# Latent attention: rows of 256 and 384 keys in steps of four heads, an earlier bias table, and one division in four on VectorE

**Trace summary.** One profiled execution on the slowest core, in us unless ns is written; L12 is line 12 of the kernel. 1 busy time (PEld: TensorE's weight loads), 2 busy tenths in 40 slices (PEclk: granted clock), 3 DMA queues, 4 the chain that ended last, 5 costly groups with the idle time before them and its releaser, 6 DMA issues.

```text
span 1795.7 us, 21904 instructions
## 1 busy us (share of the span) xinstructions
PE 1782.0 (99%) x8577; PEld 1457.1 (81%) x8577; DVE 1273.8 (71%) x1680; ACT 812.4 (45%) x1072; POOL 303.9 (17%) x244
## 2 busy tenths in 40 slices
PE   9999999999999999999999999999999999999998
PEld 7888888888877668888888879888888888888887
DVE  7896868686889865767686888766456555846757
ACT  6753534343444863444343455566323343323324
POOL 0004000000055864000000041111012311011012
PEclk9999999999999999999999999999999999999999
DMA  6333352444234003452525232222332324431512
GB/s 236 94 118 114 74 187 73 138 121 114 66 101 150 15 1 118 135 170 48 171 56 172 41 113 71 71 71 71 110 104 81 105 82 141 141 118 48 176 59 76
DMA packets 153350, 186.39 MB, mean 104 GB/s; under 512 B 8704, under 2 KB 121472, under 8 KB 153248
## 3 DMA queue, kind: packets, MB, share of 16 engines
q1 hardware_dynamic: 144800, 165.86, 28.4%
q0 software_dynamic: 7760, 18.35, 5.0%
q10 hardware_dynamic: 688, 0.79, 0.1%
HBM read 182.71 MB, written 2.14 MB: 103 GB/s over the span
## 4 chain that ended last, share of the span: by engine, by line
PE 86%; DVE 8%; ACT 3%; issue 2%; POOL 1%; DMA 0%; SPq 0%; DVEq 0%; ACTq 0%; POOLq 0%
PE bank L1030 27%; PE bank L1032 26%; PE bank L1031 26%; PE bank L1251 1%; PE bank L1066 1%; DVE work L2507 1%; PE bank L1277 1%; DVE t L2504 1%; DVE wlo L2103 1%; DVE XC L2200 1%; PE bank L1385 1%; ACT whi L1508 1%; DVE work L2482 1%; PE bank L1402 1%; PE bank L1255 1%
## 5 line engine op out<-in xcount | busy, mean ns | idle before, releaser
L1030 PE MATMUL bank<-Ahi,whi 128*128 128x512 f32 (+1 forms) x1400 | 547.8, 391 | 1.0 <-DVE wlo L2129 0.9
L1032 PE MATMUL bank<-Ahi,wlo 128*128 128x512 f32 (+1 forms) x1400 | 543.3, 388 | 0.0
L1031 PE MATMUL bank<-Alo,whi 128*128 128x512 f32 (+1 forms) x1400 | 543.1, 388 | 0.0
L2103 DVE TENSOR_TENSOR wlo<-stage,whi 128x2048 fp32r<-128x2048 f32 (+1 forms) x133 | 305.5, 2297 | 174.9 <-ACT whi L1508 174.8
L1508 ACT ACTIVATE whi<-stage 128x2048 fp32r<-128x2048 f32 (+1 forms) x139 | 262.5, 1889 | 189.4 <-PE bank L1032 157.1
L1030 PEld LDWEIGHTS bank<-Ahi,whi 128*128 128x128 f32 x1400 | 262.2, 187 | 61.3 <-issue 6.6
L1032 PEld LDWEIGHTS bank<-Ahi,wlo 128*128 128x128 f32 x1400 | 262.2, 187 | 54.5
L1031 PEld LDWEIGHTS bank<-Alo,whi 128*128 128x128 f32 x1400 | 262.3, 187 | 54.2 <-issue 1.2
L1030 PE MATMUL bank<-whi,Hh 128*128 128x512 f32 x602 | 234.8, 390 | 0.0
L1031 PE MATMUL bank<-wlo,Hh 128*128 128x512 f32 x602 | 234.2, 389 | 0.0
L1032 PE MATMUL bank<-whi,Hl 128*128 128x512 f32 x602 | 234.2, 389 | 0.0
(11 more groups left out here) (364 smaller groups left out, 2490.4 us busy)
## 6 DMA issues: line engine op xcount, KB each, us to landing
stage<-in_mlp_w_up SPq DMA_DIRECT2D x32, 1024.0 KB, 5.4
stage<-in_w_in SPq DMA_DIRECT2D x22, 1024.0 KB, 5.0
stage<-in_w_ffn_in SPq DMA_DIRECT2D x22, 1024.0 KB, 4.9
quad<-in_mlp_w_down SPq DMA_DIRECT2D x16, 1024.0 KB, 7.1
stage<-in_mlp_w_down SPq DMA_DIRECT2D x16, 1024.0 KB, 5.3
quad<-in_mlp_w_down POOLq DMA_DIRECT2D x8, 1024.0 KB, 8.8
stage<-in_rec_w_in SPq DMA_DIRECT2D x6, 1024.0 KB, 5.1
stage<-in_att_w_in SPq DMA_DIRECT2D x6, 1024.0 KB, 5.1
```

Source lines behind the costliest of these rows:

```text
L1030: e.matmul(ps, hi, rh, start=first, stop=False, skip_group_check=onto)
L1031: e.matmul(ps, hi, rl, start=False, stop=False, skip_group_check=onto)
L1032: return e.matmul(ps, lo, rh, start=False, stop=last, skip_group_check=onto)
L2103: e.tensor_tensor(lo_of(u)[:, 0:nk, 0:n], source(u), f32(hi_of(u)[:, 0:nk, 0:n]), ALU.subtract).then_inc(s_lo[slot_of[u]], 1)
```

**Timings so far.**

| what | value |
|---|---|
| time, median of 3 (lowest to highest) | 1796.82 us (1796.36 to 1796.99) |
| profiled execution, its time / its span | 1796.9 us / 1795.7 us |
| busy, share of the span | PE 99%, DVE 71%, ACT 45%, POOL 17% |
| chain that ended last, by engine | PE 86%, DVE 8%, ACT 3% |
| granted TensorE clock | full speed throughout |
| block 2 (384 keys), 8 steps of two heads | 617.57 to 638.82 us, 21.25 us |
| block 3 (512 keys), second and third step of four heads | 645.27 and 651.63 us start, 6.4 us each |
| first score of block 1 on VectorE (L2482) | 2.92 us of the chain, beside a GpSimd subtraction of 4.59 us (L801) |

**Task.**

```python
def dsa_mixer(h, w_in, kv_norm_g, w_uk, w_uv, w_o, rel_bias):   # S = 512, 16 heads, latent 128, top 128 keys
    q, c, qi, ki, wi = jnp.split(h @ w_in, ATT_IN_SPLITS, axis=-1)
    c = rms_norm(c, kv_norm_g)
    q_lat = jnp.einsum('bshd,hdc->bshc', q, w_uk) * ATT_SCALE
    def block(args):                                            # 128 queries
        q_lat_b, qi_b, wi_b, pos_b = args
        dots = jax.nn.relu(jnp.einsum('bqhd,bsd->bqhs', qi_b, ki))
        score = jnp.einsum('bqh,bqhs->bqs', wi_b, dots)
        score = jnp.where(causal[None], score, -jnp.inf)
        _, idx = lax.top_k(score, topk)
        c_sel = jax.vmap(lambda cb, ib: cb[ib])(c, idx)
        bias = jnp.moveaxis(rel_bias[t5_bucket(dist)], -1, 2)
        logits = jnp.einsum('bqhc,bqkc->bqhk', q_lat_b, c_sel) + bias
        p = jax.nn.softmax(logits, axis=-1)
        return jnp.einsum('bqhk,bqkc->bqhc', p, c_sel)
    ...
    o = jnp.einsum('bshc,hcv->bshv', o_lat, w_uv).reshape(B, S, H_ATT * D_V)
    return o @ w_o
```

**Modification.** Blocks 1 and 2 go by steps of four heads as block 3 did. In those, step t gathers the pair t - 3, whose transposes were copied during the step before, and the pair t - 2, whose transposes are made and copied within this step. Every fourth division of block 2 moves from GpSimd to VectorE. Three rounds of the search leave the projections, and steps 2 to 7 (block 0) make two halves each instead of one; in blocks 1 and 2 a step of four heads makes two, behind its first and third tile. The two matmuls of the bias table, and their copies on ScalarE, stand ahead of the second group of dots. GpSimd's first subtraction for the query weights waits for the third score of block 1.

```diff
-    ring.add(*dot_groups[1], ("gv", 0), ("gv", 1))
+    ring.add(("gv", 0), ("gv", 1), *dot_groups[1])
...
-    for t in range(24):
+    for t in range(8):
         ring.add(("s", 2 * t), ("s", 2 * t + 1))
...
-    for t in range(24, 32, 2):
+    for t in range(8, 32, 2):
         ring.add(*[("s", 2 * t + x) for x in range(4)])
         ring.add(*[("t", 2 * t - 4 + x) for x in range(4)])
...
     def scaled_by_dve(i):
 
-        return tiles[i][0] == 3 and i % 4 == 3
+        return tiles[i][0] >= 2 and i % 4 == 3
...
         e.tensor_tensor(cvar[:, :], cT[:, :], cT[:, :], ALU.mult).then_inc(s_csq, 1)
+        e.wait_ge(*scored((1, 3)))
         lo(("q", 0))
...
-        dots_of(dot_groups[1])
         e.wait_ge(s_oh, 32)
         for i in range(2):
             ps = begin(("gv", i))
             e.matmul(ps[0:16, 0:320], rb[:, :], oh[:, i * 320:(i + 1) * 320], start=True, stop=True).then_inc(*ring.put(("gv", i)))
+        dots_of(dot_groups[1])
...
-        for t in range(24):
+        for t in range(8):
             logits(t)
             if t < 8:
                 values_of(t // 2, t % 2)
...
             if t >= 4:
-                for pair_ in gathers(t):
-                    gather(pair_)
-        for t in range(24, 32, 2):
+                gather(t - 4)
+        for t in range(8, 32, 2):
             logits(t, 4)
             for i in range(2 * t - 4, 2 * t):
                 turn_p(i)
+            if t == 8:
+                gather(4)
             gather(t - 3)
             gather(t - 2)
...
-        weighted(dot_groups[1])
-        hi(u_of["q", 0] + 1)
         for i in range(2):
             e.wait_ge(*ring.full(("gv", i)))
             e.activation(gv[:, i * 320:(i + 1) * 320], ring.bank(("gv", i))[0:16, 0:320], ACT.Copy).then_inc(*ring.take(("gv", i)))
+        weighted(dot_groups[1])
+        hi(u_of["q", 0] + 1)
...
-        for t in range(24, 32, 2):
+        for t in range(8, 32, 2):
             for x in (0, 1):
                 exponent(2 * t + 2 * x)
                 exponent(2 * t + 2 * x + 1)
                 for i in (2 * t - 4 + 2 * x, 2 * t - 3 + 2 * x):
                     if not by_dve(i):
                         copy_pT(i)
-            if t in (26, 30):
+            if t in (10, 14, 18, 22, 26, 30):
                 copy_out_hi((t - 3) // 4)
...
-            for _ in range(2 * (4, 4, 7, 8, 4, 3, 2, 2)[m]):
+            for _ in range(2 * (4, 4, 7, 8, 4, 2, 1, 1)[m]):
                 next(search)
...
-        for t in range(24):
+        for t in range(8):
             soften(2 * t)
             if t:
                 over_sum(2 * t - 1)
-            if 2 <= t <= 21:
+            if t >= 2:
                 next(search)
             soften(2 * t + 1)
+            if t >= 2:
+                next(search)
             over_sum(2 * t)
             if t < 8 and t % 2 == 1:
                 copy_values(t // 2)
-            if t in (8, 12, 16, 20, 23):
-                out_lo((t + 1) // 4 - 2)
+        for t in range(8, 32, 2):
+            for x in range(4):
+                soften(2 * t + x)
+                if x or t == 8:
+                    over_sum(2 * t + x - 1)
+                if t < 22 and x % 2 == 0:
+                    next(search)
+                if by_dve(2 * t - 4 + x):
+                    copy_pT(2 * t - 4 + x)
+            over_sum(2 * t + 3)
+            if scaled_by_dve(2 * t + 3):
+                scale_p(2 * t + 3)
+            if t in (8, 12, 16, 20, 24, 26, 30):
+                out_lo({26: 5, 30: 6}.get(t, t // 4 - 2))
...
-        for t in range(24, 32, 2):
-            for x in range(4):
-                soften(2 * t + x)
-                if x or t == 24:
-                    over_sum(2 * t + x - 1)
-                if by_dve(2 * t - 4 + x):
-                    copy_pT(2 * t - 4 + x)
-            over_sum(2 * t + 3)
-            scale_p(2 * t + 3)
-            if t in (26, 30):
-                out_lo((t - 6) // 4)
```

More of the change, by code:

```diff
@@ L658, in pT_read @@
         return i - 7 if i < 32 else 2 * i - 38 if i < 36 else i - 3
-    def gathers(t):
-        return [t - 4] if t < 19 else [15, 16] if t == 19 else [t - 3]
     def scaled_by_dve(i):
-        return tiles[i][0] == 3 and i % 4 == 3
+        return tiles[i][0] >= 2 and i % 4 == 3
     def by_dve(i):
@@ L1259, in turn_p @@
             if scaled_by_dve(i):
-                e.wait_ge(s_pd, (i - 48) // 4 + 1)
+                e.wait_ge(s_pd, (i - 32) // 4 + 1)
             else:
-                e.wait_ge(s_p, i + 1 - max(i - 47, 0) // 4)
+                e.wait_ge(s_p, i + 1 - max(i - 31, 0) // 4)
             transposes(("t", i), [p_of(i)[:, k * 128:(k + 1) * 128] for k in range(j + 1)])
@@ L1797, in scalar_program @@
                 copy_pT(2 * t - 3)
-            if t in (7, 11, 15, 19, 22):
-                copy_out_hi(t // 4 - 1)
-        for t in range(24, 32, 2):
+            if t == 7:
+                copy_out_hi(0)
+        for t in range(8, 32, 2):
             for x in (0, 1):
```

**Predicted.** TensorE was taken to set the end, with attention steps tied to other engines. Block 1 plus 3.2, block 2 plus 1.8, block 0 plus 1.5, front minus 1.7, block 3 minus 0.6: plus 4.2, 1801.0 us, range 1791.5 to 1805.5.

**Outcome.** Run time stayed within half a per cent, up by 0.32%.

The changed kernel takes 1802.56 us (median; 1802.26 to 1803.76) against 1796.82 us: 1.0032 times the kernel before, 95% interval [1.0023, 1.0041]. It is 5.7 us slower.

What follows compares the result with a forecast made beforehand.

Steps and rivals of the forecast that it cites:

- A step of four in block 1: Block 1's merged steps: a chain within each makes 4.7 us against 3.9, plus 3.2 us over four steps.
- Block 2: plus 1.8 us: Block 2's merged steps: about 5.9 us against 5.3, except in the step without search; plus 1.8 us.
- Block 0: plus 1.5 us: Block 0: six more search halves of 0.68 us no longer fit on VectorE; plus 1.5 us.
- Before the steps: minus 1.7 us: Ahead of attention: moved search and GpSimd subtraction free VectorE by several us, but TensorE is nearly full; minus 1.7 us.
- Start of block 3: minus 0.6 us: Where block 3 begins: a short wait for GpSimd is lost; minus 0.6 us.
- The strongest other side: Attention steps stay TensorE-bound; start-ups (3 us), front (1.7) and block 3's wait (0.6) count: 1791.5 us; faster had 0.25.
- saved start-ups: Merged attention steps: fewer, longer TensorE batches save 0.4 us per merged pair of steps, 3 us over eight.

**Why the forecast of plus 4.2 us was right, and which of its terms were not.**

The forecast was 1801.0 us, slower by 4.2; measured are 1802.56 us, slower by 5.7. The main cause is the one forecast: the steps of four heads. With the steps of two put back, and the divisions of block 2 back on GpSimd, the kernel took 1795.46 us, 7.1 us less than with the whole change. The terms of the sum fared less well than their total, and part of its nearness is luck: block 3's start came out about 2.0 us worse than forecast and block 1 0.7, against 1.1 better before the steps and 0.5 in block 0.

- **A step of four in block 1 is set by a chain within it, about 4.7 us instead of 3.9 per four heads.** Right. The last two steps measured 4.66 and 4.67 us. The chain of waits goes from the penalty matmul over half a search round on VectorE (0.61 us), the second tile's exponential and two copies on ScalarE (0.55 us) to the gather. Moving the search halves one tile later, with the same work, took 3.0 us off the time. The block as a whole grew by 3.93 us, not 3.2, since its first two steps are longer, 5.11 and 5.07 us. Both lose it at their logits, which take 1.95 and 1.53 us instead of 1.13. In the first, the chain has VectorE's last copy of the values (0.60 us) ahead of the last tile's logits. In the second, the second tile takes the PSUM bank of the first step's last tile, which VectorE had softened only at 605.63 us; that this is the whole of it was read from the trace and not tried.
- **A part was left out: the banks.** TensorE's longest waits in these stages were not for the copies (1.8 us in seven waits) but, ahead of them, for the second tile's `soften` to free a PSUM bank for the last transpose (3.6 us in seven). Both waits hang on the same second tile, so the length of the step came out as forecast.
- **Block 2: plus 1.8 us, from steps of 5.9 us instead of 5.3, except the one without search.** Right in sum: 23.06 us against 21.25. The steps took 5.52, 6.05, 5.95 and 5.54 us against 4.60, 5.70, 5.47 and 5.48 for the same heads before; the fourth, without search, is hardly longer, as forecast, and half of the growth lies in the first.
- **Block 0: plus 1.5 us for six more search halves.** Measured 0.98, too large by 0.5.
- **Before the steps: minus 1.7 us, from the search taken out and from the GpSimd subtraction kept off VectorE's first score, with TensorE "nearly full there".** The size was 2.8 us, and the second reason fell as far as VectorE goes. With the bias table and the GpSimd wait alone, three scores took 1.66 us instead of 4.09. But a later VectorE instruction with two inputs in SBUF met the subtraction instead (1.65 us instead of 0.74), and VectorE then waited 2.4 us for TensorE and ScalarE, 1.9 more than before. The Trainium skill ("SBUF — State Buffer", section "Who interferes with whom") says that a VectorE instruction with two SBUF inputs contends with a GpSimd instruction that reads SBUF; the trace agrees, 2.92 us for the first score beside the subtraction and about 0.5 without. What these two edits did give was time on TensorE: it came to the product behind the last scaling of the queries 1.6 us sooner, and then stood 2.49 us for that scaling instead of 0.58, and the steps started 0.33 us later than before. The search rounds moved out of the projections bring that scaling forward, from 584.47 us to 581.47, and in the changed kernel TensorE no longer waits for VectorE there. The gain of 2.8 us is thus of both together; by the trace of before, the search alone could have ended waits of only 0.6 us of TensorE and 1.0 us of its weight loads, an estimate that no run tests.
- **Start of block 3: minus 0.6 us.** Wrong in sign, and the largest miss: a wait of 1.54 us, and in the profiled execution a first step 1.41 us longer. The step loop of VectorE that was taken over for block 2 makes block 3's penalty row at the end of the step from t = 22, behind the last reciprocal and a division, while before it was made 2.8 us ahead of block 3's first logits, at 635.99 us. The short wait for GpSimd did end, but without the late row and the low clock the first step was only 0.15 us shorter than before (6.30 us against 6.45). VectorE's two rows that TensorE's logits waited for:

```profile
643.16 0.74 DVE L2564 TENSOR_SCALAR pt<-pt,stat 128x384 f32<-128x384 f32 x1
643.83 0.41 DVE L2595 TENSOR_SCALAR pen<-work 128x512 bf16<-128x512 f32 x1
```

  With that one instruction at the start of the step the kernel took 1801.03 us, 1.5 us less. The forecast looked only at the wait for GpSimd that would end, and not at where the merged loop makes this row.

The 7.1 us of the steps of four, with the divisions, come apart as follows. The search halves ahead of the second and fourth tile cost 3.0 us (measured by their order alone), the late penalty row 1.5 us (by its order alone), and with both mended the kernel took 1798.26 us, which leaves 2.8 us over the kernel with steps of two: by the traces 2.0 in block 1 (17.72 us against 15.73) and 0.7 in block 2 (21.95 against 21.25). Of those 2.8 us, the gather's wait for copies made in the same step is not the main part: with block 1's gathers one pair later the time was 1798.08 us and its steps after the first still 4.1 to 4.3 us long. In that trace VectorE has no gap between one step's search half and the next step's first tile at two of three borders, and at the third the chain goes over GpSimd's divisions. With both orders mended, the division on VectorE stands on the chain in two of block 2's four steps, 0.57 us each. Which of these makes up the rest stays open: none was varied alone.

The strongest other side, that TensorE would stay the limit and saved start-ups would count (3 us), did not come about: TensorE's busy time in block 1 is 16.21 of 19.51 us, where it was 15.54 of 15.57. Start-ups were saved, four heads' logits taking 1.13 us in one batch where two batches of two took 1.40, but a start-up that is saved on an engine that then waits is worth nothing.

**What to carry to other kernels.**

Before steps are merged, write down for the larger step the chain that begins and ends on the limiting engine: if that engine's last work in a step needs a result that other engines make within the same step, the step is as long as that chain, and fewer start-ups do not help. Work that fills an engine's gaps, like the search here, belongs behind the tile that the others wait for: one line of order was worth 3.0 us of 7.1. When a loop is merged, look where single instructions for the next stage end up in it; one of 0.41 us at the end of a step, behind the step's last division, made TensorE wait 1.54 us.

**What was not expected of the hardware.**

In the profiled execution of the changed kernel TensorE's granted clock was 1.00 up to its wait of 1.54 us, and 0.57 over the 3.71 us behind it: 0.50, its lower level of 1.2 GHz, in each of the three microseconds from 645.00, and 1.00 again from 649. Four heads' logits of block 3 took 3.33 us instead of 1.99 before. The Trainium skill ("TensorE: Matmul & The Clock Gate", section "What's actually happening") says that an idle array falls to 1.2 GHz and that activity lifts it to 2.4; the trace agrees with the two levels, 0.50 and 1.00. With the search halves moved, a wait of the same 1.54 us left the clock at 1.00, so a wait of this length does not always cost the clock. The two runs are not wholly alike ahead of it: in the 20 us before the wait TensorE was busy 17.63 us in the first and 18.55 in the second. What decided stays open. The low clock is the likely reason why the profiled execution is 1.2 us above the median.
